# A stream of weights that starts alone: x and the small tables issued behind the first unit

## The edit

SyncE issues the first ada unit ahead of `cols` and not behind it. ScalarE first computes the exponential of `cols`, waits for the first ada unit to land, and only then issues x, the tables and the rows.

```diff
         @block.sync
         def _(sp):
-            sp.dma_start(cols[:, :], cols_d).then_inc(cols_in, 16)
             for n, (kind, i, j) in enumerate(STREAM):
...
                 sp.dma_start(raw_of(n), src).then_inc(raw_in[n % RING], 16)
+                if n == 0:
+                    sp.dma_start(cols[:, :], cols_d).then_inc(cols_in, 16)
...
+            act.wait_ge(cols_in, 16)
+            act.activation(cond_t[:, 0, :], cols[:, C_C:C_C + KC], ACT.Exp, scale=-1.0).then_inc(cond_e, 1)
+            act.wait_ge(raw_in[0], 16)
             act.dma_start(xt[:, :, :], xt_in_d).then_inc(xt_in, 16)
             act.dma_start(rel_sb[:, :], rel_d).then_inc(aux_in, 16)
             act.dma_start(hot[:, :], hot_d).then_inc(aux_in, 16)
             act.dma_start(row_b[:, :], rows_d).then_inc(rows_in, 16)
-            act.wait_ge(cols_in, 16)
-            act.activation(cond_t[:, 0, :], cols[:, C_C:C_C + KC], ACT.Exp, scale=-1.0).then_inc(cond_e, 1)
             act.wait_ge(xt_in, 16)
             act.activation(flat(x_sq[:, :, :]), flat(xt[:, :, :]), ACT.Square).then_inc(x_sq_ok, 1)
```

## The program it belongs to

```python
def reference(x, c, rel_bias, ln1_g, ln2_g, ada_w, ada_b, w_o, mlp_w1, mlp_w2, a_w_qkv, ...):
    cond = jax.nn.silu(c)
    mod = cond @ ada_w[0] + ada_b[0]                 # 2048 x 12288
    sh1, sc1, g1, sh2, sc2, g2 = [t[:, None, :] for t in jnp.split(mod, 6, axis=-1)]
    h = rmsnorm(x, ln1_g[0]) * (1.0 + sc1) + sh1     # x: 1 x 512 x 2048, float32
    o = swa_sink_mixer(h, a_w_qkv[0], a_q_norm[0], a_k_norm[0], a_sinks[0], rel_bias)
    x = x + g1 * (o @ w_o[0])
    h = rmsnorm(x, ln2_g[0]) * (1.0 + sc2) + sh2
    x = x + g2 * (jnp.square(jax.nn.relu(h @ mlp_w1[0])) @ mlp_w2[0])
    return x
```

## Where the time went without the edit

| | |
|---|---|
| median of 3 runs | 732.67 us (730.45 to 733.28) |
| the profiled execution | 734.9 us, span of its slowest core 733.1 us |
| spans of the eight cores | 726.7 to 733.1 us |
| busy: TensorE, VectorE, ScalarE, GpSimd | 85%, 76%, 45%, 8% |
| HBM read, rate over the span | 236.56 MB, 323 GB/s |
| queue of the weights, share of 16 DMA engines | 94.6% |
| landing of a 1 MB ada unit, median from its issue | 13.7 us |

### One profiled run, no edit

One profiled execution on the slowest core, in us unless ns is written; L12 is line 12 of the kernel. 1 busy time (PEld: TensorE's weight loads), 2 busy tenths in 40 slices (PEclk: granted clock), 3 DMA queues, 4 the chain that ended last, 5 costly groups with the idle time before them and its releaser, 6 DMA issues.

```text
span 733.1 us, 6729 instructions; the slowest of 8 cores (726.7 to 733.1 us)
## 1 busy us (share of the span) xinstructions
PE 619.5 (85%) x2532; PEld 492.5 (67%) x2532; DVE 557.9 (76%) x425; ACT 329.4 (45%) x330; POOL 56.4 (8%) x49
## 2 busy tenths in 40 slices
PE   3589999998788757787744799999989899999997
PEld 3588878786566535554634587777757687877776
DVE  1895878887769997878696577888777777777566
ACT  3013131244443323333223466667666576757374
POOL 0020202041101000000034300000000000000000
PEclk9999676678678758776665679999999888888888
DMA  8999999999999999999999799999999999999970
GB/s 257 343 345 333 332 335 341 342 338 338 339 349 330 338 342 344 339 337 342 343 346 328 277 288 308 338 344 341 343 344 322 343 342 344 338 328 345 341 257 37
DMA packets 33260, 237.52 MB, mean 324 GB/s; under 512 B 3878, under 2 KB 3910, under 8 KB 4684
## 3 DMA queue, kind: packets, MB, share of 16 engines
q1 hardware_dynamic: 32976, 235.48, 94.6%
q10 hardware_dynamic: 252, 1.61, 0.9%
HBM read 236.56 MB, written 0.52 MB: 323 GB/s over the span
## 4 chain that ended last, share of the span: by engine, by line
PE 41%; DMA 25%; DVE 15%; issue 9%; ACT 7%; POOL 3%; POOLq 0%; ACTq 0%; SPq 0%; DVEq 0%
PE ps L328 11%; PE ps L329 11%; PE ps L334 11%; DMA raw<-in_wo 9%; DMA raw<-in_w 8%; DVE acc L698 6%; DVE w_lo L679 6%; ACT w_hi L506 5%; DMA raw<-in_ada 4%; PE ps L356 4%; DMA raw<-in_qkv 3%; POOL xt L909 3%; PE ps L403 2%; PE ps L415 1%; DVE acc L692 1%
## 5 line engine op out<-in xcount | busy, mean ns | idle before, releaser
L679 DVE TENSOR_TENSOR w_lo<-raw,w_hi 128x2048 fp32r<-128x2048 f32 (+1 forms) x138 | 310.1, 2260 | 128.6 <-ACT w_hi L506 111.7
L506 ACT CAST w_hi<-raw 128x2048 fp32r<-128x2048 f32 (+1 forms) x138 | 257.4, 1880 | 227.6 <-DMA raw<-in_qkv 108.3
L328 PE MATMUL ps<-w_hi,act_hi 128*128 128x512 f32 x448 | 204.7, 457 | 49.3 <-ACT w_hi L506 43.3
L329 PE MATMUL ps<-w_hi,act_lo 128*128 128x512 f32 x448 | 200.5, 447 | 0.0
L698 DVE SCALAR_TENSOR_TENSOR acc<-raw,cond,acc 128x1024 f32<-128x1024 f32 x154 | 189.6, 1281 | 6.7 <-DMA raw<-in_ada 5.4
L328 PEld LDWEIGHTS ps<-w_hi,act_hi 128*128 128x128 f32 x448 | 100.2, 224 | 81.6 <-issue 53.7
L334 PE MATMUL ps<-w_lo,act_hi 128*128 128x512 f32 x448 | 138.1, 439 | 6.7 <-DVE w_lo L679 6.1
L334 PEld LDWEIGHTS ps<-w_lo,act_hi 128*128 128x128 f32 x448 | 96.6, 220 | 34.7 <-DVE w_lo L679 14.8
L329 PEld LDWEIGHTS ps<-w_hi,act_lo 128*128 128x128 f32 x448 | 101.1, 226 | 20.5
L328 PE MATMUL ps<-w_hi,hid_hi 128*128 128x512 f32 x128 | 54.4, 425 | 0.2
L329 PE MATMUL ps<-w_hi,hid_lo 128*128 128x512 f32 x128 | 53.2, 415 | 0.0
(11 more groups left out here) (95 smaller groups left out, 284.7 us busy)
## 6 DMA issues: line engine op xcount, KB each, us to landing
raw<-in_w SPq DMA_DIRECT2D x94, 1024.0 KB, 13.0
raw<-in_ada SPq DMA_DIRECT2D x88, 1024.0 KB, 13.7
raw<-in_qkv SPq DMA_DIRECT2D x24, 1024.0 KB, 13.3
raw<-in_wo SPq DMA_DIRECT2D x16, 1024.0 KB, 14.3
raw<-in_w SPq DMA_DIRECT2D x4, 512.0 KB, 4.4
xt<-in_xt ACTq DMA_DIRECT2D x1, 1536.0 KB, 10.6
out_y<-y SPq DMA_DIRECT2D x2, 256.0 KB, 2.0
cols<-in_cols SPq DMA_DIRECT2D x1, 61.5 KB, 6.1
```

Of the source, the lines that this page charges most:

```text
L328: pe.matmul(ps[:, bank, :], hi[:, k, :], w_hi[:, w % SPLIT_HI, k, :], start=first and k == 0, stop=False)
L329: mm = pe.matmul(ps[:, bank, :], lo[:, k, :], w_hi[:, w % SPLIT_HI, k, :], start=False, stop=False)
L506: act.copy(flat(w_hi[:, w % SPLIT_HI, 0:chunks(m), :]), raw_of(m)).then_inc(hi_ok, 1)
L679: dve.tensor_tensor(flat(w_lo[:, w % SPLIT_LO, part, :]), raw_of(n), flat(w_hi[:, w % SPLIT_HI, part, :]).bitcast(F32), ALU.subtract).then ...
```

## A guess before measuring

The prediction took the kernel to be bound by its stream of 237.5 MB of weights, not by an engine. From 732.7 us it took off about 1 us, the opening's gain with the lateness absorbed: 731.7 us, range 728.5 to 735.5.

## Measured

Change in run time: +0.99%.

The changed kernel took 740.79 us (median of 4 runs, 736.98 to 744.37) against 732.73 us for the kernel before: a ratio of 1.0099, 95% interval 1.0071 to 1.0127. Two of the four runs took 744 us and two 737, so the median lies between two pairs. A second set of four runs, on a chip on which the kernel before takes 726.84 us, gave 732.40 us, a ratio of 1.0074 (1.0047 to 1.0100). The change makes the kernel slower by 0.7 to 1.0%; the prediction was 731.7 us.

A forecast was written before the change was run, and what follows sets the result against it.

The forecast's parts named there:

- The kernel is bound by its stream: Whole kernel: 237.5 MB of weights set the time, not an engine; DMA fully busy at 341 GB/s from 200 to 390 us.
- the opening: First 12 us: DMA moved 2.6 MB where 340 GB/s would give 4.1 MB, a loss of 4.3 us.
- a dry ring: Ring of six units: a consumer made so late that it runs dry could move the end of the kernel.
- The gain of 1 to 1.5 us in the opening: First 12 us: holding back x and small tables fills the stream better, gaining 1 to 1.5 us.
- near 18: Landing of x: issued after unit 0 lands, 10.6 us to landing, so near 18 us instead of 11.4.
- the 7.5 us of the forecast: Start of the stream: unit 0 should land near 7.5 us instead of 14.4, and only then is x issued.
- the ring holds six units, over 15 us of stream, so VectorE's wait doesn't starve the DMA: VectorE's wait for the sums of x: about 3 us, covered by over 15 us of stream in the ring.
- TensorE's two late microseconds should be absorbed: First ada sum on TensorE: starts at about 41 us instead of 39.0, absorbed where the stream sets the pace again.
- The other side: TensorE's chain, 39 to 74 us: x at 22 us or later costs 4 to 5 us; slower by over 0.5%: 0.11.

## Review

### Why the prediction was wrong

The cause, outright: the change gives VectorE the sum of squares of x late (by 9 us on core 6, by 3.5 to 9.3 us over the eight cores), and makes everything behind it in VectorE's list late too. The ring of six units had only about 3 us to spare at unit 13, where VectorE stops a second time, and there it runs dry: 0 GB/s from 70 to 74 us on core 6. With the transfers left in their old order and only the squares of x delayed, the kernel took 740.06 us against 733.12 us, a ratio of 1.0097; the whole change has 1.0099, and 1.0074 when measured again. That experiment made the sums late on all eight cores (39.1 to 41.4 us), the change by less on some (35.6 to 40.4 us), so it shows the mechanism, and the match of the sizes is in part chance.

- **"The kernel is bound by its stream" was right**, and so it was right that only the opening or a dry ring can move the end. On one chip, averaged over the eight cores, the changed kernel was 1.9 MB behind the kernel with only cols moved at 80 us and 1.8 MB at 700 us, and ended 5.3 us later; single cores scatter from 0.3 to 12.3 us. The figure of 237.5 MB is all that the DMA moves, x and code included; the queue of the weights has 235.48 MB of it.
- **The gain of 1 to 1.5 us in the opening didn't come.** The forecast held x and the tables responsible for the low rate of the first 12 us. With them held back to 9.9 us core 6 moved 2.5 MB there, and 2.7 MB with them from the start (60, 236, 302 and 297 GB/s in stretches of 3 us). After the change, 6 to 9 us had only units and cols in flight and ran at 199 GB/s. VectorE began 2.7 us earlier on its first unit (10.96 against 13.67 us) and then waited 3.1 and 2.9 us for the third and fourth, while x was on its way beside them. The Trainium skill says in "DMA: Bandwidth & Descriptors", section "Issuing engines are not separate DMA queues", that transfers issued by different engines run on the same 16 DMA engines and interleave; the trace agrees, as x took 13.2 us from issue to landing among six queued units.
- **x came later than forecast:** 23.2 us on core 6 against "near 18". Two terms were too small: it was issued at 9.9 us, not 7.5, and it took 13.2 us, not 10.6. On core 6 ScalarE stood on cols until then, 8.7 us on its way behind the first unit, but cols isn't the whole of it. With cols first again, and x held back only for the first unit, x was issued at 8.1 to 9.2 us on the eight cores and landed no earlier (23.4 us on the slowest), and the kernel took 736.79 us against 733.12 us. So the first unit itself lands later than the 7.5 us of the forecast.
- **The step that failed was "the ring holds six units, over 15 us of stream, so VectorE's wait doesn't starve the DMA", and "TensorE's two late microseconds should be absorbed".** During that wait the DMA was indeed kept busy (a share of 0.98 from 24 to 40 us on core 6). But a stop of VectorE spends the ring, and a stop that leaves everything after it late by the same amount doesn't give it back. The second stop was there already: VectorE waits 7 us for unit 13, behind two rounds of bias matmuls of 7 us each on TensorE. Until unit 13 is done only units 0 to 18 can be issued, 19 x 1.05 MB, with x, cols and the tables 21.6 MB in all. In the kernel before, core 6 had moved 19.0 MB by 60 us (317 GB/s on average), so by this estimate the ring would have been empty at about 67.5 us, and unit 13 was done at 61.89 + 2.29 = 64.2 us: 3.3 us to spare. After the change it was done at 70.91 + 2.29 = 73.2 us, 9.0 us later, which makes an estimate of 9.0 - 3.3 = 5.7 us of lost stream. Measured on core 6: (323 - 292) GB/s x 80 us = 2.5 MB by 80 us, 7.3 us at 342 GB/s, of which (342 - 243) x 20 = 2.0 MB between 60 and 80 us, with 0 GB/s from 70 to 74 us. Some of the 1.6 us that the estimate lacks is the restart: the next unit could be issued at 73.2 us, and the DMA still moved nothing until 74 us and 250 GB/s from 74 to 76.
- **How the 9 us arise on core 6:** x is 12.1 us later at its squares (23.18 against 11.12), and the kernel before had the sums 3.0 us before VectorE took them (14.67 + 13.65 = 28.3 against 31.36). The forecast had 6.6 us for the first number and 2 us for what reaches TensorE; 8.4 us reached it there, at the start of the first ada sum (45.82 against 37.41).
- **The other side was named** (737 us, if x came at 22 us or later, with the lateness handed to the ring), near the right mechanism and 1 to 4 us short, but slower by over 0.5% was given a chance of 0.11. It put the stop down to a TensorE that is 91% busy from 60 to 200 us; what hands the lateness on is the pair of bias rounds before 70 us. The condition was met on the slowest core and on three others; the other four had x at 21.1 to 21.9 us.
- **The place of the second stop matters as much as the lateness.** With one of the two bias rounds moved from there to later places, x was as late as in the changed kernel, the DMA share from 60 to 80 us stayed at 0.99 to 1.00, and the kernel took 736.03 us, against 735.19 us for the kernel before with the same spreading. The spreading itself cost 0.4%, at a later place, from 150 to 200 us.
- **Moving cols behind the first unit costs nothing by itself:** 726.51 us against 726.84 us, though the squares of x then began some 2.5 us later than in the kernel before (12.6 to 14.3 us against 9.9 to 11.8), within the 3.0 us for which its sums lay ready.

Three things are left open. Whether cols behind the unit adds a few tenths of a per cent once x waits for it: x held back alone has 1.0056, the whole change 1.0074 and 1.0099, and the intervals overlap. How much of the change would be harmless: by estimate the ring's spare of 3.3 us says that x could be about 6 us later (3.0 + 3.3); 2.5 us later cost nothing, and no kernel between that and the whole change was tried. And why two of the four first runs took 744 us and two 737: on core 6 of the profiled one, 13.3 us slower than the same core of the kernel before, the bytes missing by 80 us explain 7.3 us.

### What to carry to other kernels

A ring's depth is its slack only once: add up every stop of its consumer up to the last one before the ring is full again, then compare two times: when the bytes that may be issued ahead of that stop run out, and when the stop ends. In a kernel bound by its stream, inputs with a long serial chain behind them (here 12 KB per partition, then a 13.65 us sum) belong first, even where they share the DMA with the stream, because here the order of the bytes cost nothing and the lateness cost 0.7 to 1.0%. When an opening runs at a low rate, look for a stretch without the suspect before blaming it.

### What the runs showed of the hardware

The same 64 matmuls of the sum of x took 13.65 us on some cores and 10.5 to 11.0 us on others of one execution, and the granted clock in the records doesn't go with it. After the change it reads the wrong way round: it is 1.00 from 24 to 40 us on the slow core 6, and on core 1, whose record falls to 0.50 by 30 us, the sum took 10.55 us. With the squares alone delayed the sum took 13.81 us on all eight cores, under a record of 0.50 on five of them and 1.00 on three. Core 1 after the change:

```profile
26.00 10.55 PE L387 MATMUL ps<-ones,x_sq 128*128 128x1 f32 x64
...
60.00:80.00 20.00, 20.00 (x104) 17.16 (x104) 12.41 (x9) 6.37 (x5) 0.00 (x0) 0.82 0.91 295
```

It matters for the ring: those 3 us are spent in the late chain, and after the change the four cores with 13.65 us moved 238 to 244 GB/s from 60 to 80 us, the other four 295 to 319. It doesn't order the ends of the cores in that execution, which were at 731.1 to 742.6 us for the first four and 727.4 to 737.9 us for the others. Core 6 shows the same contradiction with qkv matmuls of 512 columns, in the chain that ended last (start, duration, what), under a recorded clock of 1.00 from 60 to 80 us:

```profile
72.31 0.43 PE ps L330
72.74 0.43 PE ps L329
73.17 0.32 PE ps L330
73.49 0.23 PE ps L329
```

512 columns in 0.43 us are 1.2 columns per ns, and in 0.23 us 2.2, which answers to the two levels of the clock, 1.2 and 2.4 GHz. So the engine left the lower level at 73 us, while the record had the upper one throughout. The Trainium skill warns in "TensorE: Matmul & The Clock Gate", section "Seeing it yourself", that on trn2 these clock events were seen to be unreliable; here the durations decide, and they bear that out. What lets one core's sums run faster than another's was not tried.
